# Moving the w_down conversions: none beside the input, output and half-tile gate/up stages, 24 beside the paired gate/up groups, 8 beside the first down stage

**Profiler page.** The page is one execution under the profiler, slowest core; times in us unless marked ns, Lnnn a source line. Parts: engine busy times, 40 slices in busy tenths (PEclk is TensorE's granted clock), DMA queues, the critical chain, the costliest instruction groups (busy, mean ns, idle before and its releaser), DMA issues.

```text
span 2547.4 us, 31138 instructions; the slowest of 8 cores (2538.7 to 2547.4 us)
## 1 busy us (share of the span) xinstructions
PE 2452.9 (96%) x11576; PEld 1107.0 (43%) x11576; DVE 1029.9 (40%) x1559; ACT 643.2 (25%) x1188; POOL 184.7 (7%) x333
## 2 busy tenths in 40 slices
PE   5899999789999999999999999999999999999996
PEld 2344444334444444444444444444444444444442
DVE  4544436344444444112125553574444554400113
ACT  2333334112223232111113333431222222111111
POOL 0000000000000000001100000000000000000110
PEclk9899999899999999999999999999999999999998
DMA  9699889998787763656866734688445445354673
GB/s 211 136 127 132 180 212 199 188 154 147 133 145 134 145 123 91 223 173 192 235 148 116 149 66 168 229 181 150 83 86 94 87 83 88 99 183 161 172 209 105
DMA packets 71587, 378.14 MB, mean 148 GB/s; under 512 B 7824, under 2 KB 10128, under 8 KB 42000
## 3 DMA queue, kind: packets, MB, share of 16 engines
q0 software_dynamic: 48400, 310.92, 59.9%
q1 hardware_dynamic: 23040, 65.23, 8.2%
HBM read 512.97 MB, written 65.54 MB: 227 GB/s over the span
## 4 chain that ended last, share of the span: by engine, by line
PE 90%; DMA 6%; DVE 2%; issue 1%; ACT 0%; SPq 0%; DVEq 0%; ACTq 0%; POOLq 0%
PE bank L74 90%; DMA unit<-wst_gu 3%; DMA F<-xt 2%; DVE XG L86 1%; DMA unit<-wst_in 1%; DVE F L86 1%; DVE F L80 0%; ACT tt L77 0%; DVE unit L80 0%; SPq L92 0%; DVE XG L80 0%; DVE tt L80 0%; ACT L77 0%; DVEq L71 0%; DVEq L208 0%
## 5 line engine op out<-in xcount | busy, mean ns | idle before, releaser
L74 PE MATMUL bank<-XG,unit 128*128 128x512 bf16 x7840 | 1733.4, 381 | 34.8 <-DMA unit<-wst_gu 18.1
L74 PEld LDWEIGHTS bank<-XG,unit 128*128 128x128 bf16 x7840 | 770.1, 98 | 978.0 <-issue 68.1
L77 ACT ACTIVATE tt<-bank 128x512 f32<-128x512 f32 (+2 forms) x591 | 351.1, 595 | 1346.9 <-PE bank L74 1204.4
L74 PE MATMUL bank<-F,unit 128*128 128x512 bf16 x3072 | 668.9, 379 | 0.0
L74 PEld LDWEIGHTS bank<-F,unit 128*128 128x128 bf16 x3072 | 300.6, 98 | 362.5
L80 DVE TENSOR_TENSOR tt<-tt 128x512 f32<-128x512 f32 (+1 forms) x120 | 83.0, 692 | 590.5 <-ACT tt L77 585.4
L80 DVE TENSOR_TENSOR bank<-bank,tt 128x512 f32<-128x512 f32 x152 | 106.3, 699 | 360.7 <-PE bank L74 359.7
L80 DVE TENSOR_TENSOR unit<-unit 128x1024 bf16<-128x1024 bf16 x304 | 196.2, 686 | 15.8 <-DMA unit<-wst_gu 5.8
L80 DVE TENSOR_TENSOR F<-bank,tt 128x512 bf16<-128x512 f32 x138 | 95.2, 691 | 134.0 <-PE bank L74 109.7
L77 ACT ACTIVATE F<-bank 128x512 f32<-128x512 f32 (+1 forms) x200 | 115.3, 577 | 91.2 <-PE bank L74 91.1
L92 POOL DMA_DIRECT2D unit<-wst_gu x100 | 52.9, 529 | 1058.3 <-PE bank L74 1058.3
(11 more groups left out here) (40 smaller groups left out, 397.5 us busy)
## 6 DMA issues: line engine op xcount, KB each, us to landing
unit<-wst_gu POOLq DMA_DIRECT2D x100, 1024.0 KB, 9.3
unit<-wd_bf POOLq DMA_DIRECT2D x64, 1024.0 KB, 6.3
unit<-wst_in POOLq DMA_DIRECT2D x32, 1024.0 KB, 15.1
unit<-wo_bf POOLq DMA_DIRECT2D x32, 1024.0 KB, 8.9
unit<-wd_bf POOLq DMA_DIRECT2D x32, 768.0 KB, 4.9
wd_bf<-wst_dn POOLq DMA_DIRECT2D x32, 704.0 KB, 15.6
F<-xt SPq DMA_DIRECT2D x32, 512.0 KB, 7.9
tt<-xt SPq DMA_DIRECT2D x64, 256.0 KB, 5.1
```

What stands on the lines that cost most here:

```text
L74: return self.engine.matmul(out, **kw) if self.engine is not None else Nothing()
L77: return self.engine.activation(**kw) if self.engine is not None else Nothing()
```

**Starting point.**

- median of 3 runs: 2553.37 us (2548.76 to 2675.45)
- the profiled execution: 2549.12 us
- its span, slowest core: 2547.4 us
- TensorE busy: 2452.9 us (96%)
- VectorE, ScalarE, GpSimd busy: 40%, 25%, 7%
- DMA queue that GpSimd issues to: 310.92 MB, 59.9% of 16 engines
- chain that ended last: PE 90%, DMA 6%

**Reference program.**

```python
h = rms_norm(x, ln_mix_pre)
gate_b, gate_c, u, v = split(h @ w_in)                 # 2048 -> 4096
y_conv = head_norm(gate_b * short_conv_causal(gate_c * u, conv_w))
y_pool = head_norm(pool(v) @ pool_w) * pool_scale
x = x + rms_norm(concat(y_conv, y_pool) @ w_out, ln_mix_post)
hf = rms_norm(x, ln_ffn_pre)
ff = (silu(hf @ w_gate) * (hf @ w_up)) @ w_down        # 2048 -> 5632 -> 2048
x = x + rms_norm(ff, ln_ffn_post)
```

**Modification.**

`CONV_IN_AT` and the calls of `conv_dn` in the input, output and half-tile stages go. The paired groups of the first pass issue 24 conversions, spread evenly over the 38 groups, where they issued 16 beside every second of the first 32. The last eight are issued beside the first four column blocks of the first down stage. The loads, their order and the other engines' programs stay.

```diff
-CONV_IN_AT = [4, 5, 8, 9, 12, 13]
+N_CONV_GU = 24
...
-                    if p == 0 and s in CONV_IN_AT:
-                        conv_dn(CONV_IN_AT.index(s))
                 for h in range(2):
                     for i in range(8):
                         done(("out", p, h, i))
-                        if p == 0 and i % 3 == 0:
-                            conv_dn(6 + 3 * h + i // 3)
                 for h in range(2):
                     for f in range(STD_P):
                         done(("std", p, h, f, 0), ("std", p, h, f, 1))
-                        if p == 0 and f < 2:
-                            conv_dn(12 + 2 * h + f)
                 for n in range(NG):
                     if n >= 1:
                         done(("gu", p, n - 1))
                     if n == NG - 1:
                         gone.add(("sums", p))
-                    if p == 0 and n < 32 and n % 2 == 0:
-                        conv_dn(16 + n // 2)
+                    if p == 0 and n * N_CONV_GU // NG != (n + 1) * N_CONV_GU // NG:
+                        conv_dn(n * N_CONV_GU // NG)
                 done(("gu", p, NG - 1))
                 for h in range(2):
                     for c in range(8):
                         for ch in range(3):
                             done(("dn", p, h, c, ch))
+                            if p == 0 and h == 0 and c < 4 and ch < 2:
+                                conv_dn(N_CONV_GU + 2 * c + ch)
```

**Predicted.** TensorE, busy for 96% of the span, was taken to set the time, leaving only its gaps and low-clock stretches to win back. 2553 - 25 (early stalls relieved) + 2 (down stage) gave about 2530 us, range 2514 to 2550.

**Outcome.** The kernel needs nearly the same time, 0.48% less.

The change makes the kernel faster by half a per cent: the ratio of the time after to the time before is 0.9952, 95% interval 0.9936 to 0.9968. The medians are 2540.51 us and 2550.46 us, 6 runs each. The profiled execution took 2541.21 us.

What follows compares the result with a forecast made beforehand.

Steps and rivals of the forecast that it cites:

- What bounds the kernel, and the relief: Half-tile gate/up stage and first paired groups: TensorE loses 32 us with DMA engines full; about 25 us come back.
- Eight more conversions over the paired groups are harmless: Paired groups, first pass: 32 us of added transfers over 440 us at a DMA share of about 0.74 cost nothing.
- A conversion is about 4 us: All stages: 704 KB at about 182 GB/s, the rate from the undisturbed stretch, take a full set of engines about 4 us.
- 1 to 3 us: First down stage, first half: charge for eight conversions, 32 us in about 75 us already 0.65 busy, units loaded four ahead.
- The way to the other side that was named: Down units: conversions sharing GpSimd's queue hold them up, some 40 us of stalls against 25 us won, ending at about 2570 us.

Runs made afterwards that it cites:

- a second run that kept the wait: The changed kernel with eight semaphores for the conversions instead of four, same transfers at the same places; ratio 0.9941 to the kernel before.

**Why the prediction was right on the direction and too high on the gain.**

The main cause of the measured outcome: taking 16 conversions out of the first three stages is worth about 35 us, and two new waits, in stretches where the DMA engines are now fuller, give some 20 us of it back. With both new waits removed (a tile of its own for the norm factors, and the eight conversions of the first down stage left out) the kernel ran at 0.9864 of the time before (35 us less); the change itself ran at 0.9952 (12 us less). The forecast was 2530 us, a gain of 23 us; the median was 2540.5 us.

- **What bounds the kernel, and the relief: right, and larger than forecast.** The prediction said that TensorE starves in the half-tile gate/up stage and the first paired groups because the DMA engines are full there, and that some 25 of 32 us come back. With the early conversions left out and nothing put in their place, the kernel took 0.9868 of the time before, 34 us less, and the waits of 340 to 580 us fell from 23.9 to 5.3 us in the mean of the cores. The traces after the change show 27 us of such a gain: in the mean of the cores 22 us of TensorE's work came back in the stretch that the prediction counted, 446 to 573 us, and 5 us in the 64 us ahead of it, which it left out. Where the rest lies isn't shown; from the chip on which the 34 us were measured there is no trace of the kernel before.
- **"Eight more conversions over the paired groups are harmless": the step that failed first.** It compared a mean DMA share with 1. From 560 to 960 us the share rose from 0.74 to 0.78 (by core) to 0.87 to 0.89, and hardly a unit was late. Late was a small serial pair that the prediction did not look at: the store of the norm factors of a later tile of tokens and, behind it in the same tile, a 256 KB chunk of x. The store, which took 2.0 to 2.4 us before, now met GpSimd's transfers; on one core store and chunk took 6.97 + 13.91 us where a group takes 12.3 us. ScalarE waited for the chunk ahead of the evacuations (which empty TensorE's result buffers), and TensorE behind it, 5.4 to 8.3 us on every core. With a tile of its own for the factors this wait was gone at the same 24 conversions, and the ratio went from 0.9952 to 0.9912, 10 us, each measured against the kernel before on its own chip (7 us against a second run that kept the wait, at 0.9941). With all 24 conversions at the places of the change this wait was 7.3 to 9.1 us in the mean of the cores in three kernels, with two of them shifted by a group 5.0 us, with only 16 at the old places 4.1 us: the added conversions make it longer, but they are not all of it.
- **"A conversion is about 4 us": mis-sized.** The prediction took the bytes written, 704 KB, at the rate of a stretch that moved other things. Leaving out the eight conversions of the first down stage took 47 us of full DMA time away, about 6 us each in that traffic. So 47 us, not 32, came to a half stage of 75 us that was 0.65 busy: by this estimate 96 us of transfers in 75 us.
- **"1 to 3 us" for the down stage: wrong for that reason.** Units loaded four ahead cover about 25 us (12 units are the 75 us of half the stage). The median landing of a down unit is 6.1 us without these conversions and 23.9 us with them, and the latest ones on the slowest core's chain took 27.2 and 34.3 us, so they came too late. TensorE waited 6.0 to 9.2 us per core and was short of 13 us of work on the slowest one. Leaving these conversions out, with the other wait already gone, gave 12 us (0.9912 to 0.9864).
- **The way to the other side that was named** (GpSimd's queue holds the down units up) did not happen as a queue effect: with eight semaphores for the conversions instead of four, so that GpSimd waits for an older one, the waits for down units (9.1 us in the mean, 8.5 us with four, the 0.9 us on VectorE that all kernels have included) and the time stayed.

The Trainium skill, page "DMA: Bandwidth & Descriptors", section "Issuing engines are not separate DMA queues", says that transfers run on the same 16 DMA engines and interleave, whichever engine started them. The trace agrees: the chunk that SyncE issued took 13.9 us beside a unit load and a conversion that GpSimd issued, while the shortest from 560 to 1010 us took 2.6 us. The same page's section "Rules for kernel authors" advises to issue a transfer early and wait for it late. The run with the own tile, in which the chunk was issued 3 us ahead of the store instead of behind it, agrees: no wait, at the same traffic.

What stays open: why the early relief alone, with the 16 conversions at their old places, already delays the store. The trace shows the step just ahead of it: the gate/up unit issued 9.4 us before the store landed after 11.4 to 13.2 us instead of 8.4 to 11.1 us, so the store met it on the DMA engines, and the chunk went out after 2.9 to 4.5 us instead of 2.1 to 2.4 us. Why that unit takes longer then, no run here tells. The times of a core count from its own first instruction, so the traces can't say whether the cores meet at the memory.

**What to carry to other kernels.**

Price a move of DMA work by what the same transfer costs the engines in the trace, not by its bytes, and add it to the busy time of the very stretch that takes it: here 47 us beside 49 us in 75 us. Then look in that stretch for pairs of transfers that wait for each other inside one step of the loop, and for the in-order engine that waits for them; here such a pair broke while the bulk loads of the paired groups still came in time. Where a buffer alone makes the pair serial, try a second buffer before a better place for the traffic: here the buffer gave 10 us, and shifting two conversions gave nothing clear of the noise.

**What the runs showed of the hardware.**

A conversion from DRAM to DRAM (704 KB of bf16 out of twice as many float32 bytes) cost about 6 us of all 16 DMA engines in the first down stage, and the 1024 KB loads of bf16 down units beside it landed in 6.1 us (median) when alone with the chunks of x and in 23.9 us with seven conversions in the same 100 us. A 256 KB store took 2.0 us with the engines otherwise idle and 6.97 us where GpSimd's queue held 73% of them at its start. A 256 KB chunk took between 2.6 and 23.5 us to land on the slowest core from 560 to 1010 us after the change. The granted clock fell to 0.92 in the stretch with the new wait and was 1.00 in the half-tile stage, where it had been 0.87 and 0.94: here the starved stretch cost more than its waits. In the mean of the cores 27 us of work came back from 382 to 573 us, against 20 us of waits from 340 to 580 us.
